# An encoder layer with expert retrieval on eight cores: the order of spread, choice, dots and comparisons, and the layout of the weight stream

### What does this kernel compute?

```python
q = (h @ w_pq).reshape(Bsz, S, PEER_HEADS, 2, PEER_KEY_HALF)
s = jnp.einsum('bshcd,hcnd->bshcn', q, sub_keys)
v1, i1 = lax.top_k(s[..., 0, :], K)                 # K = 16 of 128 keys
v2, i2 = lax.top_k(s[..., 1, :], K)
top, pos = lax.top_k(cand, K)                       # cand: the 16 x 16 sums
expert = i1[pos // K] * N_KEYS + i2[pos % K]        # per token: 8 heads x 16 experts
gate = jax.nn.softmax(top, axis=-1)
act = jax.nn.gelu(jnp.einsum('td,tkd->tk', xt, u_tab[et]))
out = jnp.einsum('tk,tkd->td', gate * act, v_tab[et])
```

### Which lines change?

Three things change. In PLAN, the last two `spread` are parted: one comes before the last `keys`, and the last `spread` and `line` are followed by three `dot` before the first two `same`. The comparison that makes `keep` moves from `flag` (once for each of 32 tiles) to `put` (once for four tiles), and `count` is laid out with its three numbers side by side. In HBM, four successive units of the stream form a block in which partition p of unit 0, 1, 2 and 3 lie side by side (8 KB each), so that the 128 pieces of a unit lie 32 KB apart, where they were one run of 1 MB.

```diff
-peer keys line peer*3 spread peer keys line peer*2 keys spread*2 line*2
-same*2 dot*4 flag dot*3 flag dot gelu dot weigh same dot*3 flag same dot*3 flag same dot take dot gelu
+peer keys line peer*3 spread peer keys line peer*2 spread keys line
+spread line dot*3 same*2 dot*2 flag dot*3 gelu flag dot weigh same dot*3 flag same dot*3 flag same dot take dot gelu
...
+TOGETHER = 4
...
-        count = at("count", 217, [P, 3, TILES], F32, 512)
+        count = at("count", 217, [P, TILES, 3], F32, 512)
...
+        def stream_unit(n):
+            return a["stream"][n // TOGETHER, :, n % TOGETHER, :]
...
-                    sp.dma_start(unit_slot(u)[:], a["stream"][n]).then_inc(s_land[HOME[u]], 16)
+                    sp.dma_start(unit_slot(u)[:], stream_unit(n)).then_inc(s_land[HOME[u]], 16)
...
                 elif kind == "flag":
...
-                    dve.tensor_scalar(keep[:, w], total[:, w], 1.5, None, ALU.is_le)
                     step(dve.tensor_scalar(drop[:, w], total[:, w], 1.5, 2.0 * NEXPERT, ALU.is_gt, ALU.mult))
...
                     k = rest[0]
                     w = slice(4 * k, 4 * k + 4)
+                    step(dve.tensor_scalar(keep[:, w], total[:, w], 1.5, None, ALU.is_le))
                     dve.wait_ge(s_turn_w, k + 1)
-                    dve.wait_ge(s_keep, 4 * k + 4)
...
-    return np.stack(units), kr
+    units += [np.zeros((P, SW), np.float32)] * (-len(units) % TOGETHER)
+    rows = np.stack(units).reshape(-1, TOGETHER, P, SW).transpose(0, 2, 1, 3)
+    return np.ascontiguousarray(rows), kr
```

More of the change, by code:

```diff
@@ L463, in _ @@
             sp.dma_start(early[:], a["early"]).then_inc(s_const, 16)
-            sp.dma_start(ring[0][:], a["stream"][0]).then_inc(s_land[0], 16)
+            sp.dma_start(ring[0][:], stream_unit(0)).then_inc(s_land[0], 16)
             sp.dma_start(bc_in[:], a["ssm_bc"]).then_inc(s_bc, 16)
@@ L675, in _ @@
                         act.activation(same[q % SAME][:, c0:c1], same[q % SAME][:, c0:c1], ACT.Relu, bias=1.0, scale=-1.0,
-                                       accum_out=count[:, 1 + y[1], n:n + 1]).then_inc(s_sweep["A"], 1)
+                                       accum_out=count[:, n, 1 + y[1]:2 + y[1]]).then_inc(s_sweep["A"], 1)
                 elif kind == "gelu":
@@ L1187, in _ @@
                     dve.scalar_tensor_tensor(same[q % SAME][:, c0:c0 + P], picks[:, P * n:P * (n + 1)], mine, later[:],
-                                             ALU.is_equal, ALU.mult, accum_out=count[:, 0, n:n + 1]).then_inc(s_diag, 1)
+                                             ALU.is_equal, ALU.mult, accum_out=count[:, n, 0:1]).then_inc(s_diag, 1)
                     for y in [y for y in SWEEPS if y[0] == n and n in SWEPT_BY_VECTOR]:
@@ L1195, in _ @@
                         dve.tensor_scalar(same[q % SAME][:, c0:c1], picks[:, h0 + c0:h0 + c1], mine, None, ALU.is_equal,
-                                          ALU.add, accum_out=count[:, 1 + y[1], n:n + 1]).then_inc(s_sweep["D"], 1)
+                                          ALU.add, accum_out=count[:, n, 1 + y[1]:2 + y[1]]).then_inc(s_sweep["D"], 1)
                 elif kind == "flag":
@@ L1203, in _ @@
                         dve.wait_ge(*swept(*y))
-                    step(dve.scalar_tensor_tensor(total[:, w], count[:, 1, w], count[:, 2, w], count[:, 0, w], ALU.add,
-                                                  ALU.add))
-                    dve.tensor_scalar(keep[:, w], total[:, w], 1.5, None, ALU.is_le)
+                    step(dve.scalar_tensor_tensor(total[:, w], count[:, n, 1:2], count[:, n, 2:3], count[:, n, 0:1],
+                                                  ALU.add, ALU.add))
                     step(dve.tensor_scalar(drop[:, w], total[:, w], 1.5, 2.0 * NEXPERT, ALU.is_gt, ALU.mult))
```

### What does the profiler show before the change?

How to read it: one execution, slowest core, us unless ns; L and a number is a source line. 1 busy time by engine, 2 the same in 40 slices (tenths; PEclk the granted TensorE clock), 3 DMA queues, 4 the chain that set the end, 5 groups by cost and what they waited for, 6 DMA issues and landing times. The chain is left out here.

```text
span 612.3 us, 7038 instructions; the slowest of 8 cores (602.4 to 612.3 us)
## 1 busy us (share of the span) xinstructions
PE 446.4 (73%) x2616; PEld 193.7 (32%) x2616; DVE 265.5 (43%) x800; ACT 180.8 (30%) x262; POOL 196.1 (32%) x250
## 2 busy tenths in 40 slices
PE   0799869969899979795676547675404655899985
PEld 0544324345554334462110002343401111233332
DVE  5840100026798010200000020668599999889402
ACT  3601212100311234211010002111295999486000
POOL 2199898700036120000000000033276555324320
PEclk9999979969899989799855567777656566799898
DMA  8999999999999999999999999999989999969993
GB/s 237 325 335 337 338 339 332 342 337 335 330 336 333 340 338 338 335 334 335 330 341 336 328 338 333 338 310 323 323 275 315 333 335 325 356 213 310 322 339 158
DMA packets 28180, 196.79 MB, mean 321 GB/s; under 512 B 3893, under 2 KB 4021, under 8 KB 4318
## 3 DMA queue, kind: packets, MB, share of 16 engines
q1 hardware_dynamic: 18432, 131.89, 64.1%
q0 software_dynamic: 9216, 63.08, 30.9%
q10 hardware_dynamic: 498, 1.37, 0.8%
HBM read 200.10 MB, written 0.26 MB: 327 GB/s over the span
## 5 line engine op out<-in xcount | busy, mean ns | idle before, releaser
L1572 PE MATMUL bank<-same,own_w 128*32 128x512 f32 (+2 forms) x288 | 59.9, 729 | 48.1 <-DVE own_w L1170 23.6
L782 POOL DMA_INDIRECT extra<-in_experts_u,idx x16 | 26.8, 1672 | 197.0 <-DVEq L1153 179.9
L1291 PE MATMUL bank<-ring,hT 128*32 128x512 f32 x376 | 52.8, 662 | 14.1 <-DMA ring<-in_stream 13.5
L1303 PE MATMUL bank<-ring,hT 128*128 128x512 f32 x128 | 59.4, 620 | 1.5 <-DMA ring<-in_stream 1.5
L669 ACT ACTIVATE same<-picks,pick_m 128x2048 f32<-128x2048 f32 (+13 forms) x34 | 49.9, 1495 | 18.7 <-PE bank L1572 18.6
L675 ACT ACTIVATE same<-same 128x2048 f32<-128x2048 f32 (+13 forms) x34 | 47.6, 1402 | 0.3
L909 DVE TENSOR_TENSOR ssm_m<-bank,bb_rows 128x512 f32<-128x512 f32 x16 | 10.3, 684 | 71.4 <-PE bank L1393 71.3
L1572 PEld LDWEIGHTS bank<-same,own_w 128*32 128x32 f32 x288 | 12.7, 125 | 84.5 <-issue 49.9
L1164 DVE SCALAR_TENSOR_TENSOR extra<-extra,h_rep 128x2048 f32<-128x2048 f32 x16 | 36.0, 2284 | 0.0
L1303 PEld LDWEIGHTS bank<-ring,hT 128*128 128x128 f32 x128 | 25.0, 200 | 34.6 <-issue 33.8
L1164 DVE SCALAR_TENSOR_TENSOR ring<-ring,h_rep 128x2048 f32<-128x2048 f32 x16 | 35.9, 2285 | 0.0
(11 more groups left out here) (338 smaller groups left out, 803.9 us busy)
## 6 DMA issues: line engine op xcount, KB each, us to landing
ring<-in_stream SPq DMA_DIRECT2D x93, 1024.0 KB, 23.4
extra<-in_stream SPq DMA_DIRECT2D x29, 1024.0 KB, 30.8
x<-in_x SPq DMA_DIRECT2D x2, 1024.0 KB, 9.6
bc_in<-in_ssm_bc SPq DMA_DIRECT2D x1, 1024.0 KB, 15.2
keysT<-in_keysT ACTq DMA_DIRECT2D x1, 1024.0 KB, 11.5
ring<-in_kr SPq DMA_DIRECT2D x1, 512.0 KB, 19.2
ring<-in_experts_v,rest_of POOLq DMA_INDIRECT x18, 13.0
extra<-in_experts_u,idx POOLq DMA_INDIRECT x16, 14.3
```

The costliest lines, as they stand in the source:

```text
L782: pool.indirect_dma_start(out=slot(g)[:], out_offset=None, in_=a["experts_u"], in_offset=at_).then_inc(s_gath[g % SLOTS], 16)
L1291: last = pe.matmul(o, source[stage](k), w[:, 512 * j:512 * (j + 1)], start=p == 0, stop=p == parts - 1)
L1303: last = pe.matmul(o[t][:], hT[:, 4 * p + j, t * P:(t + 1) * P], w[:, 512 * j:512 * (j + 1)], start=p == 0 and j == 0, stop=p == 3 and j == 3)
L1572: last = pe.matmul(bub[h][32 * j:32 * (j + 1), c:512], own_w[:, n, :], same[PIECE[n, h] % SAME][:, 512 * j + c:512 * (j + 1)], start=n == ...
```

### What were the times without the change?

| | before |
|---|---|
| median of 3 runs | 610.52 us (609.01 to 612.9) |
| the profiled execution: time / span | 614.15 us / 612.3 us |
| PE / DVE / ACT / POOL busy | 446.4 / 265.5 / 180.8 / 196.1 us |
| DMA | 196.79 MB, mean 321 GB/s |
| HBM stream queue (q1) / gather queue (q0) | 131.89 MB / 63.08 MB |

### What was expected?

The prediction took the kernel to be bound by its transfers until the expert stage, and unfed transfer time as what could shorten it. It took 5.5 of 9.8 us lost: 610.5 - 5.5 = 605.0 us, range 599.5 to 610.5.

### What happened to the run time?

New time over old: 0.9854, so faster.

| | before | after |
|---|---|---|
| median of 4 runs each | 610.3 us (609.01 to 612.9) | 602.5 us (600.31 to 603.28) |
| ratio | | 0.9854, 95% interval 0.9813 to 0.9895 |
| the profiled execution: time / span | 614.15 / 612.3 us | 600.31 / 598.5 us |

The kernel became 1.5% faster. The two profiled executions lie 13.8 us apart, the medians 7.8 us: that pair of traces overstates the change by 6 us and can show where the time went, not how much. Medians are over all executions, while ratios leave out the few in which some cores ran slower at a lower clock, so a ratio can differ by about 0.1% from the quotient of the medians.

The account below looks back on a forecast made before the run.

Parts of the forecast that it names:

- The order, forecast at 5.5 us: Around the expert gathers: VectorE arrives some 7 us sooner, and 5.5 us of 9.8 us of lost transfer time are won.
- The mechanism named: At VectorE's 6.57 us wait for the last picks: three dots of 2.29 us each fill it, and gathers continue earlier.
- less at the flags than VectorE wins: At the late gathers: VectorE some 7 us sooner, but ScalarE shares the comparisons and gets its picks only 2 to 3 sooner.
- two losses of transfer time: In the expert stage: 3.4 us lost from 430 to 460 us at 297 GB/s, 6.4 us from 530 to 560 at 263.
- the starved gathers of the first: From 430 to 460 us: GpSimd waits 5.63 us for the first dot before gathering into its slot; 3.4 us lost.
- 9.8 us of lost transfer time: Both stretches of unfed transfers, 430 to 460 and 530 to 560 us; 5.5 us of it was taken as gain.
- continue 6.6 us earlier: At the wait for the first dot: once three dots fill it, the gathers continue about 6.6 us earlier.
- The layout, priced at zero: In the stream: pieces stay 8 KB, only 32 KB apart; scattered 8 KB gathers already reach 333 GB/s, so zero.
- The rival: In the stream: 3% slower with pieces 32 KB apart, 12 us more, near 617 us; slower by over 1% had chance 0.07.
- The dropped comparisons for `keep`: On VectorE: 24 comparisons dropped save at most 3.6 us, less by overlap; counted as 1 us.

Follow-up runs that it names:

- The order alone: The changed kernel with the units of the stream lying one behind the other again (1 MB runs), all else as changed: 605.86 us, ratio 0.9920 to the kernel before.

### Why the prediction held, and where its steps did not

The main cause: VectorE no longer stands idle in front of the first comparison, so the flags of the comparisons, which release the last expert gathers, are made earlier, the last by 4.0 us. (A flag here is the row number that `flag` writes into `rest_of`, without which the v_tab gather of that tile can't start.) With the three early dots put back behind the comparisons, the changed kernel took 608.38 us instead of 603.85 us in the same round of runs, as much as the kernel before with nothing but the new layout (also 608.38 us). With three reductions that nobody needs, 6.92 us together, put into VectorE ahead of the first comparison, the gain went as well (ratio to before 0.9953, against 0.9889 for the changed kernel and 0.9972 for the layout alone), although the first gathers into used slots stayed early. With these gathers held back and VectorE left alone, it stayed (0.9872). The 45th gather starts 1.1 us after its flag in every trace; counted from the 14th, it starts after 98 us in the changed kernel and after 102 us both with the dots put back and with the reductions, while from the 31st to the 41st the three lie within 0.7 us of each other. So the delay enters where gathers wait for flags, and a wait of the earlier gathers is made up before that.

**The total.** Forecast were 605.0 us in a range of 599.5 to 610.5 us; 602.5 us came out. The direction and the range hold. The outcome, 1.5% faster, lies in the band over 1% faster (chance 0.46) and not in the one within 1% (0.47), which was called a little likelier and holds the forecast itself. The forecast gain of 5.5 us was 7.8 us in the first runs and 6.2 us (610.09 - 603.85) in the second. By the second, 4.9 us are the order's and 1.7 us the layout's, which the forecast put at nothing.

**The order, forecast at 5.5 us.** The order alone took 605.86 us against 610.09 us, by the ratio 4.9 us. The mechanism named (three dots of 2.29 us each fill the time in which VectorE waits for the picks, and the flags follow) is what the runs show. The prediction also expected less at the flags than VectorE wins, because ScalarE shares the comparisons. The runs show such a loss: reductions that put the first comparison 6.7 us later put the last flag only 4.0 us later. Whether ScalarE is the reason was not tested. The idle time ahead of the first comparison was 7.9 us with only the new layout (mean of the cores) and none in the changed kernel. Parting the two `spread` took 3.0 us of it and moved neither the last flag nor the time; the early dots took the other 4.9 us, and the last flag moved by 4.0 us (from 134.3 to 130.3 us after the 14th gather).

The step that failed is the accounting. The prediction counted two losses of transfer time, 3.4 us from 430 to 460 us and 6.4 us from 530 to 560 us, and took the starved gathers of the first as part of what is won. On the mean of the cores the early dots won (336.0 - 326.4) / 336 x 30 = 0.9 us from 430 to 460 us, gave 0.7 us back from 460 to 520 us (336.0 against 339.8 GB/s), and won (311.0 - 280.4) / 336 x 40 = 3.6 us from 520 to 560 us. With only the gathers held back, the transfers lost 1.8 us from 430 to 460 us and had them again by 560 us: from 430 to 560 us that kernel moved 328.4 GB/s on the mean and the changed kernel 328.3, against 318.4 with the dots put back. The mistake was to read a wait of GpSimd of 5 to 7 us as time lost to the kernel. That the transfers go on in it is plausible, as a gather took 14.3 us from issue to landing by the page before. The loss itself was not a misreading of one core: in the profile before, the slowest core moved 297 GB/s from 430 to 460 us and the eight cores 303 on the mean (251 to 346). What the run with only the gathers held back shows is that such a loss is made up later. The gathers were also to continue 6.6 us earlier; the gap between the 14th and the 15th shrank from 8.0 us (new layout alone) to 3.3 us, by 4.7.

That 5.5 us came so near 4.9 us is in part luck. It was a chosen share of 9.8 us of lost transfer time, of which the first 3.4 us were worth next to nothing.

**The layout, priced at zero.** The kernel before with nothing but the new layout was 1.7 us faster (ratio 0.9972, 0.9958 to 0.9985), a fifth to a quarter of the total. The term that the forecast put at nothing was thus a small gain. The argument was that scattered 8 KB rows of gathers come as fast (333 GB/s) as the stream (335 GB/s). The two rates lie 0.6% apart, which is 2.4 us of the stream's 394 us, so the argument could not exclude 1.7 us either way. The rival, a stream slower by 3% and a kernel of 617 us, did not come. The Trainium skill, DMA: Bandwidth & Descriptors, section "Latency and other measured facts", reports, for copies between tensors in HBM, rates that fall with row pitches of 512 KiB and more. This kernel's 32 KB pitch was not slower than one run of 1 MB, and no run here tried a larger one. The same page's section "Specifications" puts the HBM limit of one core at about 358 GB/s. The traces stay below it: from 15 to 330 us the mean of the cores was 336 GB/s before and 338 after.

**The dropped comparisons for `keep`, counted as 1 us.** With the dots put back, `keep` moved and `spread` parted, the kernel took as long as the one before with the new layout alone (ratios 0.9970 and 0.9972), and the last flag came as late (134.3 us after the 14th gather in both). Nothing of that microsecond is seen at the end. The two intervals together leave some 1.4 us open, so the times alone do not exclude it.

Open: in which stretch the new layout wins its 1.7 us. With the layout alone and with the order alone the mean rate from 15 to 330 us is 336.1 GB/s; the last load of the stream is issued 1.5 us earlier with the new layout (334.6 and 336.2 us), in one execution of each. Other block sizes were not tried.

### What carries over to other kernels?

An idle stretch of an engine is worth what the engine's later results release. Ask where its next deadline lies: here the idle time of VectorE at 437 us was paid for at 520 to 560 us, by gathers waiting for flags. Where many transfers are under way, a late issue need not be lost time. Look at the bytes of that stretch and of the ones behind it, on all cores, before counting it. And when an engine that works in strict order waits for a result, put independent work with ready inputs in front of the wait.

### What did the runs show of the hardware?

With 8.7 and 9.4 us (means) between two successive gathers of GpSimd, 1 MB each, instead of 3.3 us, the rate from 430 to 460 us fell only to 326 and 316 GB/s, from 336. This is no fixed price: with 8.0 us between them it was 330 GB/s in the kernel with the layout alone, and with 7.3 us 303 GB/s in the profile before. With the 128 pieces of 8 KB of a load 32 KB apart instead of in one run of 1 MB, the kernel was 0.3% faster.
